# Moving the conditioning products of a two-layer mixture-of-experts kernel from its router stages into its attention stages

### What is the reference?

```python
def first_block(x, ...):
    for i in range(2):
        h = rms_norm(x, attn_norm[i])
        x = x + (diff_attention(h, ...) if i == 0 else mla_attention(h, ...))   # 8 heads each
        h = rms_norm(x, ffn_norm[i])
        x = x + hier_moe(h, ...)        # router: best of 8 groups, then 2 of its 8 experts; 64 experts of width 256
    return x

def second_block(x, c, w_ada, b_ada, ...):
    mod = jax.nn.silu(c) @ w_ada + b_ada            # 1024 x 6144: the conditioning products
    sh1, sc1, ga1, sh2, sc2, ga2 = jnp.split(mod, 6, axis=-1)
    h = modulate(rms_norm_2(x, g_attn), sh1, sc1)
    x = x + ga1[:, None, :] * hybrid_mixer(h, ...)
    h2 = modulate(rms_norm_2(x, g_mlp), sh2, sc2)
    x = x + ga2[:, None, :] * conv_glu_mlp(h2, ...)
    return rms_norm_2(x, g_final)
```

### What was edited?

The first conditioning object covers groups 0 and 1 (16 units over 8 heads); the third (group 2, 8 units over 8 heads) becomes the filler of the second attention stage and is planned ahead of it; the second object and the filler calls of the router stages are gone.

```diff
-        cond1 = Conditioning(0, 1, HEADS)
+        cond1 = Conditioning(0, 2, HEADS)
...
-        def moe(layer, name, x_ready, x_free, filler, after_norm=None):
+        def moe(layer, name, x_ready, x_free, after_norm=None):
...
                 i.then_inc(logits.sem, 1)
-                filler.tensor(pe, 0)
-                filler.tensor(pe, 1)
...
                 i.then_inc(counted.sem, 1)
-                filler.tensor(pe, 2)
...
-                        filler.bank_read(pe)
...
                 i.then_inc(rank_spread.sem, 1)
-                filler.tensor(pe, 3)
                 all_blocks(pe, block)
...
-                    if i is None and b == 0:
-                        filler.scalar(act, 3)
...
-        cond2 = Conditioning(1, 2, 4)
-        m1 = moe(0, "m1", o1.ready, a1.ready, cond2)
+        m1 = moe(0, "m1", o1.ready, a1.ready)
...
+        cond3 = Conditioning(2, 3, HEADS)
         a2 = attention_stage("a2", l_turned, [latent_head(h) for h in range(HEADS)], MLA_QK ** -0.5, P,
-                             lambda h, dve: at["causal"])
+                             lambda h, dve: at["causal"], filler=cond3)
...
-        cond3 = Conditioning(2, 3, 4)
-        m2 = moe(1, "m2", o2.ready, a2.ready, cond3, lambda pool: conditioning_gpsimd(pool))
+        m2 = moe(1, "m2", o2.ready, a2.ready, lambda pool: conditioning_gpsimd(pool))
```

### What does the profiler show before the change?

The page is one execution under the profiler, slowest core; times in us unless marked ns, Lnnn a source line. Parts: engine busy times, 40 slices in busy tenths (PEclk is TensorE's granted clock), DMA queues, the critical chain, the costliest instruction groups (busy, mean ns, idle before and its releaser), DMA issues.

```text
span 1759.3 us, 24503 instructions
## 1 busy us (share of the span) xinstructions
PE 1532.6 (87%) x9438; PEld 991.2 (56%) x9438; DVE 606.1 (34%) x1466; ACT 253.3 (14%) x746; POOL 110.0 (6%) x170
## 2 busy tenths in 40 slices
PE   7988999787997878889999787997878898999998
PEld 3444565454664544455566454664544776688843
DVE  3453432121222222383432122222212226377721
ACT  2142111000110000252110000000000205111100
POOL 1301000000000000130000000000000116000000
PEclk9998899898999989898899898999998999999999
DMA  9643769999979999631769999989999940444400
GB/s 313 255 172 120 275 258 416 422 422 422 419 313 422 422 422 410 259 121 34 269 256 413 422 422 422 422 329 422 422 422 408 307 143 27 156 164 147 149 19 24
DMA packets 117244, 512.83 MB, mean 291 GB/s; under 512 B 11872, under 2 KB 46620, under 8 KB 64952
## 3 DMA queue, kind: packets, MB, share of 16 engines
q1 hardware_dynamic: 115504, 507.56, 72.9%
q0 software_dynamic: 1648, 4.33, 0.8%
q10 hardware_dynamic: 24, 0.02, 0.0%
HBM read 510.80 MB, written 1.07 MB: 291 GB/s over the span
## 4 chain that ended last, share of the span: by engine, by line
PE 34%; DMA 16%; DVE 3%; ACT 2%; issue 1%; SPq 1%; POOL 0%; POOLq 0%; DVEq 0%; ACTq 0%
DMA ring<-in_moe_w_up 16%; PE bank L1903 8%; PE bank L1039 6%; PE bank L1918 4%; PE bank L309 3%; PE bank L1687 3%; PE bank L1025 3%; PE bank L1054 1%; PE bank L1067 1%; PE bank L355 1%; SPq L1404 1%; PE bank L493 1%; PE bank L425 0%; PE bank L809 0%; PE bank L245 0%
## 5 line engine op out<-in xcount | busy, mean ns | idle before, releaser
L1039 PE MATMUL bank<-ring,hT 128*32 128x256 f32 (+1 forms) x4096 | 291.0, 416 | 102.6 <-DMA ring<-in_moe_w_up 102.3
L1039 PEld LDWEIGHTS bank<-ring,hT 128*32 128x32 f32 (+1 forms) x4096 | 169.4, 123 | 235.0 <-issue 166.2
L1025 PEld LDWEIGHTS bank<-A,hn 128*128 128x128 f32 x1152 | 279.6, 334 | 15.1 <-issue 8.1
L1025 PE MATMUL bank<-A,hn 128*128 128x128 f32 x1152 | 276.0, 398 | 1.2 <-DVE A L1195 1.2
L1054 PE MATMUL bank<-ring,gtab 128*32 128x512 f32 (+1 forms) x1024 | 153.0, 678 | 44.7 <-ACT gtab L1371 44.0
L1903 PE MATMUL bank<-hT,ring 128*128 128x256 f32 (+1 forms) x736 | 152.7, 370 | 1.7 <-ACT hT L258 1.7
L1903 PEld LDWEIGHTS bank<-hT,ring 128*128 128x128 f32 x736 | 134.8, 190 | 19.2 <-DVE hT L263 1.9
L355 PE MATMUL bank<-ring,hT 128*128 128x512 f32 (+4 forms) x352 | 124.9, 517 | 5.7 <-DVE hT L261 2.6
L1067 PE MATMUL bank<-A 128*128 128x512 f32 x272 | 125.8, 605 | 0.0
L1268 DVE TENSOR_SCALAR pT<-pT 128x256 f32<-128x256 f32 x36 | 10.6, 294 | 331.5 <-ACT pT L1377 331.5
L1217 DVE TENSOR_TENSOR hT<-bank,gains 128x512 f32<-128x512 f32 x36 | 24.9, 692 | 269.8 <-PE bank L1025 269.8
(11 more groups left out here) (274 smaller groups left out, 1368.1 us busy)
## 6 DMA issues: line engine op xcount, KB each, us to landing
ring<-in_moe_w_gate SPq DMA_DIRECT2D x128, 1024.0 KB, 16.6
ring<-in_moe_w_up SPq DMA_DIRECT2D x128, 1024.0 KB, 18.7
ring<-in_moe_w_down SPq DMA_DIRECT2D x128, 1024.0 KB, 12.4
ring<-in_w_ada SPq DMA_DIRECT2D x24, 1024.0 KB, 4.8
ring<-in_w_up SPq DMA_DIRECT2D x22, 1024.0 KB, 5.3
ring<-in_diff_w_in SPq DMA_DIRECT2D x12, 1024.0 KB, 11.5
ring<-in_w_down SPq DMA_DIRECT2D x11, 1024.0 KB, 4.9
ring<-in_w_in SPq DMA_DIRECT2D x8, 1024.0 KB, 12.1
```

The lines of the kernel that those rows point to most:

```text
L1025: i = nc.tensor.matmul(SIDE[c // 4][:, c % 4 * P:(c % 4 + 1) * P], hn[:, tt, c:D:DC], hot[:, tt, :], start=(tt == 0), stop=(tt == TT - 1))
L1039: i = nc.tensor.matmul(GATE[q * cap:(q + 1) * cap, part * FF:(part + 1) * FF], xg[:, c, q * cap:(q + 1) * cap], u[:, c, :], start=(c == 0) ...
```

### What were the times without the change?

| | before |
|---|---|
| time, median of 3 | 1753.66 us |
| profiled execution, its own time | 1761.07 us |
| profiled execution, span | 1759.3 us |
| granted TensorE clock, mean | 0.939 |
| PE busy | 1532.6 us (87%) |
| DVE busy | 606.1 us (34%) |
| ACT busy | 253.3 us (14%) |
| HBM read | 510.80 MB, mean 291 GB/s over the span |

### What happened to the run time?

The kernel now needs 0.81% more time.

The changed kernel takes 1770.08 us (median of 6 runs, 1765.18 to 1771.58), the kernel before 1753.84 us in the same runs: 16 us more, ratio 1.0081, 95% interval 1.0060 to 1.0102. The profiled execution after took 1770.13 us, a usual one.

A forecast was written before the change was run, and what follows sets the result against it. TensorE's instruction order was taken to bound the attention and router stages, and the expert weight stream what follows the first expert blocks. Terms of 4.5 + 8 + 1.6 us summed to +14 us: 1767 us, range 1757 to 1776.

The forecast's parts named there:

- The second stage: Second attention stage: the turn starts without any wait, so eight units of about 1 us add nearly all their time, 8 us.
- The first stage: First attention stage: second units fit partly into waits; 3.0 us over eight heads, raised to about 4.5 us by other costs.
- the price of the second unit: First attention stage: a second unit of 1.06 us fits into a 0.68 us wait except for 0.38 us a head.
- The routers: Both router stages: removing the units gives back little, idling lowers the clock; net +0.8 us each, 1.6 us for both.
- The idle time: Router stages: with the units moved away, TensorE would idle some 5 us.
- the gather: Router stages: after idling, the gather of 7.88 us would start at the lower clock and lose about 2.5 us.
- The delay passes on to the end: Expert stream: it starts when TensorE reaches the first blocks, so a delay ahead of it reaches the end unchanged.

### Why was the prediction right in sum, and wrong in its parts?

The forecast was 1767 us (1757 to 1776), 14 us slower; measured were 1770.08 us, 16 us slower (10.5 to 17.9 us by the interval). Its sum was 4.5 us from the first attention stage, 8 us from the second and 1.6 us from the two routers. None of the three came out as stated: the first measured 0 to 1.5 us, the second 9.9 us, and the routers gave 1.9 us back. A fourth term, 3.8 us for a lower clock behind the second stage, was missing. As measured the terms come to about 12 to 13 us. That the sum came near is in part luck: 6.5 to 8 us too much in two terms stood against 5.7 us too little in the others.

**The main cause** is the second attention stage. TensorE had no wait ahead of its turns (the transposes of a head's attention weights) there, so each unit of moved products (1 MB of conditioning weights, one unit a head) is time of the stage, and ScalarE's copy of the finished products is put into its end. The stage grew from 22.46 to 32.40 us. With this layer's move alone the kernel took 1768.43 us, 1.0076 of before; with the other layer's move alone 1756.02 us, 1.0005 of before (0.9990 to 1.0019). Of the 9.9 us, 8.6 us are the eight units and 1.3 us the copy: with the copy put behind the last head's own work, the stage took 31.10 us. With seven of the eight units cut to 64 columns of one quarter, all else left, a head fell from 3.45 to 2.69 us, the stage to 27.70 us and the kernel to 1762.42 us.

**The second stage, forecast 8 us.** The reason was right, and the units took 8.6 us. What failed is that the term held nothing for ScalarE: the copy (0.60 us) and the issue of its store (1.01 us) stood ahead of the copy of the last head's turned weights, and TensorE waited 1.88 us where 0.58 us is usual. The Trainium skill's page "TensorE: Matmul & The Clock Gate", in its section "Architectural detail: the array is 16× 32×32, not 1× 128×128", calls ScalarE's queue a strict FIFO; the trace agrees, since the weights were turned by about 815.7 us and copied at 817.06 us. The kernel before already showed this wait: its first attention stage ends with the same copy, and TensorE waited 1.92 us there.

**The missing term: the clock behind the stage, 3.8 us.** The prediction looked for a lower clock only in the routers. In the changed kernel the granted clock was 0.50 from 820 to 825 us, which is 1.2 of 2.4 GHz, soon after the wait of 1.88 us. The turns took 3.93 us for 16 matmuls, where two sets of 8 took 1.09 us each with 0.41 us between them, and the output projection 23.29 us in place of 20.84 us. With the copy put behind, the wait was 0.58 us, the clock 1.00 from 812 to 817 us, and the stretch to the router as short as before, 31.82 against 31.81 us. The Trainium skill's page "TensorE: Matmul & The Clock Gate", in its section "Part 1: The HAM clock gate", says that the half clock is the default and that recent activity lifts it; the trace agrees with its two levels, 0.50 and 1.00. The low clock is not tied to the change: of three traces in which the second stage was unchanged, one had it in the same place, also with 3.93 us for the turns, behind a wait of only 0.58 us. All three traces with the copy ahead had it, though in the one with the units cut down it cost 1.3 us and not 3.8 us; the one with the copy behind did not. So what brings it stays open, and one trace each can't give how often it comes.

**The first stage, forecast 4.5 us: wrong size.** From its first scores to the turn behind it the stage took 40.19 us, and 38.68 us in the quicker of two traces of before (40.12 us in the other): 0 to 1.5 us. The failed step is the price of the second unit. I took 1.06 us less a wait of 0.68 us, 0.38 us a head; but two units in a row take 1.92 us, so that the second costs 0.86 us, and a head grew from 3.95 to 4.05 us. What was added besides, 1.4 us once for the copy in the fourth head, was partly given back: the wait for the copy at the stage's end was 1.35 us in place of 1.92 us, and the granted clock from 110 to 120 us was 1.00, where two traces of before had 0.66 and 0.83. There TensorE had first waited 2.5 us, and 1.60 us in the changed kernel; that this is the reason is not shown. The kernel with this move alone is not measurably slower. From the first scores of this stage to those of the second the four traces with the move took 677.5 to 682.0 us and the three without it 674.9 to 681.2 us.

**The routers, forecast 0.8 us lost in each: wrong sign.** From the first router product to the first expert block they took 29.6 and 29.8 us, before 30.6 and 30.7 us: each gave back 0.95 us. The idle time came, 4.97 and 2.46 us, somewhat more than the 5 us forecast. But the gather (the matmuls that pick the tokens of a block), which was to lose 2.5 us at the lower clock, took 7.92 us with the granted clock at 0.50 for over half of it, and 7.88 us at 1.00 throughout. Its weight loads took as long, 336 and 334 ns each, and filled its time at either clock; that they set its pace is the likely reading. Only the small counting matmuls grew, from 0.39 to 0.63 us a pair. In the trace of the changed kernel a loss came just behind the first router: there the first products of the first expert block took 8.62 us with the clock at 0.50 to begin with, and 7.13 us in the second layer and in both traces of before.

**The delay passes on to the end: right in the main.** From the first scores of the second attention stage to the first product behind the second expert layer the changed kernel took 590.6 us and the second trace of before 580.3 us. So of a delay of 12.8 us ahead of the first expert block 10.3 us were left; from there to the end of the span it was 390.9 and 391.0 us. The expert layer took back 2.5 us, which is less than traces without a delay differ by: the two other traces with this layer unchanged took 583.4 and 577.1 us for the same stretch.

### What carries over to other kernels?

Filler work is free only where its engine waits at that very place: the same unit lengthened a head by 0.10 us in a stage with 0.68 us of wait a head, and by 1.14 us (2.31 to 3.45 us) in a stage without any. Count the filler's other half too, here the copy and the store on another engine, and put it behind the work that the bottleneck waits for. Look at the clock behind a new wait as well: with this one, itself worth 1.3 us, the stretch behind the stage took 3.8 us more in two traces and 1.3 us more in a third; that the wait brought it is not shown.

### What was not expected of the hardware?

The gather's 128x128 float32 matmuls, whose stationary side is read with a stride of eight elements, do not feel the half clock: 7.92 us where the granted clock was 0.50 and then 1.00, 7.88 us at 1.00 throughout, with weight loads of 336 and 334 ns. Within the first of these, in the second router of the changed kernel, four matmuls started in each us at 0.50 (875.4 to 879.4 us) and four in each us at 1.00 (880.4 to 882.4 us), with no transfers in either part. The router products of 128x72 in the same stage do feel it: 3.66 us for 16 of them behind an idle time, at 0.50, and 1.90 us for as many without, at 1.00. Their loads, read without a stride, took 330 and 192 ns. So a strided load at the full clock was as slow as an unstrided one at half.

Two units of conditioning products, 16 matmul records of 512 columns on a quarter of the array each, take 1.92 us where one takes 1.06 us: by these records some 0.2 us of a run of such products is its beginning and end, which two units in a row pay once. The ends of matmuls are modelled in these records, so the 0.2 us is an estimate.
